# A two-block transformer on one core: the second block's two layer norms are computed in another order

## The diff under test

For each norm, the sums of the first four chunks give a shift near the mean (sum / 512). It is subtracted from all eight chunks as soon as chunk 4 is added; chunks 5 to 7 get it before their own product is added. Sums and squares are then taken of the shifted values as chunks come, and the variance is the mean of squares less the square of the mean. The scaled chunk becomes x * rstd - mean * rstd on VectorE; gain and offset go to one Identity activation on ScalarE, which also makes the high part. The MLP's first unit takes both of its tiles chunk by chunk, in two banks, in every group. Weight units 0 and 1 of the first group are split earlier. The groups that hold the extra steps stand outside the loops (TensorE: the last; ScalarE: the first; VectorE: first and last). The result is stored with features as rows from x itself, without transposes and copies, and the host transposes it.

```diff
 ...
+            for c in range(KC):
+                sp.wait_ge(x_ready, 2 * KC + c + 1)
+                sp.dma_start(out[128 * c:128 * c + 128, :], x[:, c, :]).then_inc(out_stored, 16)
+            sp.wait_ge(out_stored, 16 * KC)
 ...
-            for half, done in enumerate((left_done, right_done)):
-                for t in range(TC):
-                    sp.wait_ge(done, t + 1)
-                    sp.dma_start(out[0, t * 128:(t + 1) * 128, 512 * half:512 * half + 512],
-                                 out_rows[:, t, 512 * half:512 * half + 512]).then_inc(out_stored, 16)
-            sp.wait_ge(out_stored, 16 * 2 * TC)
 ...
+            def loop_hi(j):
+                act.wait_ge(acc_ready, TAIL0 + 4 * j + 4)
+                split_hi(loop_landed(0, j), j)
+            def norm_part(turn, gain, offset):
                 for c in range(KC):
-                    act.wait_ge(cent_ready, KC * turn + c + 1)
+                    if turn == 0 and c == 5:
+                        loop_hi(0)
+                    if c < 5:
+                        act.wait_ge(cent_ready, 5 * turn + c + 1)
+                    else:
+                        act.wait_ge(*added(turn, c))
                     act.activation(sq[:, c, :], x[:, c, :], ACT.Square).then_inc(sq_ready, 1)
+                if turn == 0:
+                    loop_hi(1)
                 act.wait_ge(var_ready, turn + 2)
                 act.activation(rstd[:], rstd[:], ACT.Sqrt).then_inc(std_ready, 1)
-            norm_part(0)
-            for c in range(KC):
-                act.wait_ge(x_ready, KC + c + 1)
-                act.activation(x_hi[:, c, :], x[:, c, :], ACT.Copy).then_inc(xhi_done, 1)
-            with act.Fori(0, 4) as g:
+                for c in range(KC):
+                    act.wait_ge(u_ready, KC * turn + c + 1)
+                    act.activation(x[:, c, :], x[:, c, :], ACT.Identity, scale=gain[:, c:c + 1],
+                                   bias=offset[:, c:c + 1]).then_inc(x_ready, 1)
+                    if turn == 0:
+                        act.wait_ge(x_ready, KC + c + 1)
+                        act.activation(x_hi[:, c, :], x[:, c, :], ACT.Copy).then_inc(xhi_done, 1)
 ...
+            def x_pair(turn, p):
+                dve.wait_ge(*added(turn, 2 * p + 1))
+                dve.tensor_tensor(pair_t[p], x[:, 2 * p, :], x[:, 2 * p + 1, :], ALU.add).then_inc(xp_ready, 1)
+            def statistics(turn, c):
+                if c in (1, 3):
+                    x_pair(turn, c // 2)
+                elif c == 4:
+                    dve.wait_ge(shift_ready, turn + 1)
+                    step(dve.tensor_scalar(shift_t, (bank[4], bank[0])[turn][:], 1.0 / 512, None, ALU.mult))
+                    dve.wait_ge(*added(turn, 4))
+                    for q in range(5):
+                        dve.tensor_tensor(x[:, q, :], x[:, q, :], shift_t, ALU.subtract).then_inc(cent_ready, 1)
+                    for q in range(5, KC):
+                        ins = dve.tensor_tensor(x[:, q, :], x[:, q, :], shift_t, ALU.subtract)
+                    step(ins)
+                elif c == 5:
+                    x_pair(turn, 2)
+                    square_pair(turn + 1, 0)
+                    square_pair(turn + 1, 1)
+                elif c == 6:
+                    square_pair(turn + 1, 2)
+                elif c == 7:
+                    x_pair(turn, 3)
+                    square_pair(turn + 1, 3)
+            def norm_part(turn):
+                dve.wait_ge(mean_ready, turn + 1)
+                step(dve.tensor_scalar(mean_t, (bank[4], bank[0])[turn][:], 1.0 / D, None, ALU.mult))
+                step(dve.tensor_tensor(mean_sq, mean_t, mean_t, ALU.mult))
+                step(dve.tensor_scalar(mean_sq, mean_sq, LN_EPS, None, ALU.subtract))
+                dve.wait_ge(ssq_ready, turn + 2)
+                dve.scalar_tensor_tensor(out=rstd[:], in0=(bank[5], bank[1])[turn][:], scalar=1.0 / D, in1=mean_sq,
+                                         op0=ALU.mult, op1=ALU.subtract).then_inc(var_ready, 1)
+                dve.wait_ge(std_ready, turn + 2)
+                step(dve.reciprocal(rstd[:], rstd[:]))
+                step(dve.tensor_tensor(mean_t, mean_t, rstd[:], ALU.mult))
+                for c in range(KC + 2):
+                    if c < KC:
+                        dve.tensor_tensor(x[:, c, :], x[:, c, :], rstd[:], ALU.mult).then_inc(scaled, 1)
+                    if 1 <= c <= KC:
+                        dve.wait_ge(scaled, KC * turn + c)
+                        dve.tensor_tensor(x[:, c - 1, :], x[:, c - 1, :], mean_t, ALU.subtract).then_inc(u_ready, 1)
+                    if turn == 0 and c >= 2:
+                        x_low(KC + c - 2)
             for t in range(TAIL0, TAIL0 + KC):
                 mixed(t)
-                if t % 2:
-                    dve.wait_ge(mix_used, t - OUT0 + 1)
-                    x_pair((t - TAIL0) // 2)
-            def norm_part(turn, gain, offset):
-                dve.wait_ge(mean_ready, turn + 1)
-                step(dve.tensor_scalar(mean_t, bank[4][:], 1.0 / D, None, ALU.mult))
-                for c in range(KC):
-                    dve.tensor_tensor(x[:, c, :], x[:, c, :], mean_t, ALU.subtract).then_inc(cent_ready, 1)
-                square_pairs(turn + 1)
-                dve.wait_ge(ssq_ready, turn + 2)
-                dve.tensor_scalar(rstd[:], bank[5][:], 1.0 / D, LN_EPS, ALU.mult, ALU.add).then_inc(var_ready, 1)
-                dve.wait_ge(std_ready, turn + 2)
-                step(dve.reciprocal(rstd[:], rstd[:]))
-                for c in range(KC):
-                    step(dve.scalar_tensor_tensor(out=x[:, c, :], in0=x[:, c, :], scalar=gain[:, c:c + 1],
-                                                  in1=rstd[:], op0=ALU.mult, op1=ALU.mult))
-                    dve.tensor_scalar(x[:, c, :], x[:, c, :], offset[:, c:c + 1], None, ALU.add)\
-                       .then_inc(x_ready, 1)
-                    if turn == 0 and c:
-                        x_low(KC + c - 1)
-            norm_part(0, vec["ln1_g"], vec["ln1_b"])
-            x_low(2 * KC - 1)
-            split_lo(loop_unit(0, 0), 0)
 ...
+                            if last:
+                                statistics(1, 2 * (j - 5) + k)
 ...
+            def shift_sums(turn):
+                for p in range(2):
+                    pe.wait_ge(xp_ready, 4 * turn + p + 1)
+                    ins = pe.matmul((bank[4], bank[0])[turn][:], ones[:], pair_t[p], start=(p == 0), stop=(p == 1))
+                ins.then_inc(shift_ready, 1)
+            def norm_sums(turn):
+                means, squares = (bank[4][:], bank[5][:]) if turn == 0 else (bank[0][:], bank[1][:])
+                pe.wait_ge(cent_ready, 5 * turn + 1)
+                pe.wait_ge(xp_ready, 4 * turn + 3)
+                pe.matmul(means, ones[:], pair_t[2], start=True, stop=False)
+                for p in range(2):
+                    pe.wait_ge(pair_ready, 4 * turn + 4 + p + 1)
+                    pe.matmul(squares, ones[:], sq[:, 2 * p, :], start=(p == 0), stop=False)
+                pe.wait_ge(xp_ready, 4 * turn + 4)
+                pe.matmul(means, ones[:], pair_t[3], start=False, stop=True).then_inc(mean_ready, 1)
+                for p in range(2, 4):
+                    pe.wait_ge(pair_ready, 4 * turn + 4 + p + 1)
+                    ins = pe.matmul(squares, ones[:], sq[:, 2 * p, :], start=False, stop=(p == 3))
+                ins.then_inc(ssq_ready, 1)
 ...
+                if t == TAIL0 + 4:
+                    shift_sums(0)
+            norm_sums(0)
+            def group(g, last=False):
                 for j in range(8):
                     pe.wait_ge(lo_done, RAWC + loop_unit(g, j) + 1)
+                    if j == 0:
+                        for c in range(KC):
+                            pe.wait_ge(xlo_done, KC + c + 1)
+                            for k in range(2):
+                                ins = by_features(bank[k][:], 0, k, x_hi, x_lo, None, (c,))
+                                if c == KC - 1:
+                                    ins.then_inc(hid_ready, 1)
+                        continue
 ...
+                        if last and j == 6 and k == 0:
+                            shift_sums(1)
+            with pe.Fori(0, 3) as g:
+                group(g)
+            group(3, last=True)
+            norm_sums(1)
 ...
-    out = nc.dram_tensor("out_dram", (1, SEQ, D), F32, kind="ExternalOutput").ap()
+    out = nc.dram_tensor("out_dram", (D, SEQ), F32, kind="ExternalOutput").ap()
     build_program(nc, args, out)
     r = run_bass_kernel_spmd(nc, [arrays], core_ids=[0])
-    return r.results[0]["out_dram"]
+    return np.ascontiguousarray(r.results[0]["out_dram"].T).reshape(1, SEQ, D)
```

More of the change, by code:

```diff
@@ L1545, in second_stage @@
         hid_t = [tile(1024 + 512 * i, 512) for i in range(2)]
-        mean_t = tile(2048, 512)
+        pair_t = [tile(512 * p, 512) for p in range(4)]
```

(77 more changed lines are left out.)

## The computation

```python
def layer_norm(x, g, b):
    mu = jnp.mean(xf, axis=-1, keepdims=True)
    var = jnp.mean(jnp.square(xf - mu), axis=-1, keepdims=True)
    return (xf - mu) * lax.rsqrt(var + LN_EPS) * g + b

def second_block(x, ...):
    mix = hybrid_mixer(x, w_in, b_f, pool_w, pool_scale, w_out)
    x = layer_norm(ALPHA * x + mix, ln1_g, ln1_b)
    hid = jnp.square(jax.nn.relu(x @ w_mlp1))              # 1024 -> 4096
    return layer_norm(ALPHA * x + hid @ w_mlp2, ln2_g, ln2_b)
```

## Where the time went without the edit

| what | value |
|---|---|
| time, median of 3 runs | 1829.99 us (1829.55 to 1833.05) |
| the profiled execution: time / span | 1829.61 us / 1827.9 us |
| busy over the span: PE, DVE, ACT | 1628.2, 1197.6, 846.0 us |
| 1393 to 1439 us (first norm): PE, DVE, ACT busy | 16.81, 32.59, 15.45 us of 46.00; granted clock 0.73 |
| 1439 to 1531 us (first MLP group): PE busy | 92.00 us of 92.00, 394 matmuls; granted clock 0.97 |
| 1790 to 1828 us (second norm): PE, DVE, ACT busy | 18.84, 27.00, 7.54 us of 38.00; granted clock 0.67 |
| start of the last add of a down result | 1790.09 us |
| start of the last matmul of the last of the eight tiles before the first norm | 1400.48 us |

### One profiled run, no edit

How to read it: one execution, slowest core, us unless ns; L and a number is a source line. 1 busy time by engine, 2 the same in 40 slices (tenths; PEclk the granted TensorE clock), 3 DMA queues, 4 the chain that set the end, 5 groups by cost and what they waited for, 6 DMA issues and landing times. The chain is left out here.

```text
span 1827.9 us, 21447 instructions
## 1 busy us (share of the span) xinstructions
PE 1628.2 (89%) x7752; PEld 1329.3 (73%) x7752; DVE 1197.6 (66%) x1432; ACT 846.0 (46%) x923; POOL 192.4 (11%) x173
## 2 busy tenths in 40 slices
PE   7999899989539999999999996378998599999995
PEld 4789677768438888888888885256865488888883
DVE  7788776445269898898989886724464643443436
ACT  2422343352228878888887885313331332222321
POOL 0000000000011323233232332000000000000000
PEclk8999999989759999999999998589999799999997
DMA  8242344422049999999999995713110232323201
GB/s 308 87 143 82 115 170 146 146 70 92 4 195 372 371 364 366 371 378 373 370 371 369 367 368 187 236 56 106 47 46 24 66 95 92 92 94 112 92 0 46
DMA packets 125157, 337.68 MB, mean 185 GB/s; under 512 B 15321, under 2 KB 83033, under 8 KB 99377
## 3 DMA queue, kind: packets, MB, share of 16 engines
q1 hardware_dynamic: 113826, 320.14, 48.9%
q0 software_dynamic: 11280, 16.86, 2.7%
HBM read 341.91 MB, written 20.99 MB: 199 GB/s over the span
## 5 line engine op out<-in xcount | busy, mean ns | idle before, releaser
L1352 DVE TENSOR_TENSOR moe_expert_lo<-moe_expert_raw,moe_expert_hi 128x2048 fp32r<-128x2048 f32 x130 | 295.0, 2290 | 61.2 <-ACT moe_expert_hi L1186 61.2
L1186 ACT ACTIVATE moe_expert_hi<-moe_expert_raw 128x2048 fp32r<-128x2048 f32 x130 | 245.9, 1919 | 27.1 <-PE moe_bank L1451 25.6
L1438 PE MATMUL moe_bank<-moe_expert_lo,moe_x_hi 128*128 128x512 f32 x528 | 209.6, 397 | 0.8 <-DVE moe_expert_lo L1364 0.8
L1440 PE MATMUL moe_bank<-moe_expert_hi,moe_x_hi 128*128 128x512 f32 x528 | 206.8, 392 | 0.0
L1439 PE MATMUL moe_bank<-moe_expert_hi,moe_x_lo 128*128 128x512 f32 x528 | 206.1, 390 | 0.0
L2103 PE MATMUL second_bank<-second_cx_lo,second_c_hi 128*128 128x512 f32 x352 | 141.4, 402 | 46.7 <-DVE second_c_lo L1859 32.1
L1734 ACT ACTIVATE second_c_hi<-second_c_raw 128x2048 fp32r<-128x2048 f32 x44 | 83.7, 1907 | 125.7 <-PE second_bank L2105 125.7
L749 PE MATMUL mixer_bank<-mixer_h_lo,mixer_w_hi 128*128 128x512 f32 x320 | 130.5, 408 | 11.5 <-DVE mixer_h_lo L533 11.4
L2104 PE MATMUL second_bank<-second_cx_hi,second_c_lo 128*128 128x512 f32 x352 | 139.7, 397 | 0.0
L1859 DVE TENSOR_TENSOR second_c_lo<-second_c_raw,second_c_hi 128x2048 fp32r<-128x2048 f32 x44 | 100.8, 2293 | 59.3 <-ACT second_c_hi L1734 59.0
L2105 PE MATMUL second_bank<-second_cx_hi,second_c_hi 128*128 128x512 f32 x352 | 139.4, 396 | 0.0
(11 more groups left out here) (363 smaller groups left out, 3263.1 us busy)
## 6 DMA issues: line engine op xcount, KB each, us to landing
moe_expert_raw<-in_w_exp_up_dram SPq DMA_DIRECT2D x68, 1024.0 KB, 7.4
moe_expert_raw<-in_w_exp_down_dram SPq DMA_DIRECT2D x64, 1024.0 KB, 7.1
moe_moe_tiles<-in_w_exp_gate_dram SPq DMA_DIRECT2D x33, 1024.0 KB, 7.0
moe_shared<-in_w_exp_gate_dram SPq DMA_DIRECT2D x33, 1024.0 KB, 7.1
second_c_raw<-in_w_mlp_dram SPq DMA_DIRECT2D x32, 1024.0 KB, 5.4
mixer_raw<-in_w_in_dram SPq DMA_DIRECT2D x18, 1024.0 KB, 5.1
mixer_raw<-in_w_mod_t_dram SPq DMA_DIRECT2D x16, 1024.0 KB, 4.9
second_c_raw<-in_w_in_dram SPq DMA_DIRECT2D x8, 1024.0 KB, 12.3
```

What stands on the lines that cost most here:

```text
L1186: act_e.activation(w_hi[q][:], raw[r], ACT.Copy).then_inc(hi_done, 1)
L1352: dve.tensor_tensor(w_lo[q][:], raw[r], w_hi[q][:].bitcast(F32), ALU.subtract)\
L1438: pe.matmul(out, x_hi[s][:, c, :], lo[:, k, :], start=(h == 0 and k == 0), stop=False)
L1440: ins = pe.matmul(out, x_hi[s][:, c, :], hi[:, k, :], start=False, stop=(h == 1 and k == 3))
```

## Timing with the edit

New time over old: 0.9831, so faster.

The changed kernel takes 1800.13 us (median of 4 runs, 1799.34 to 1801.07) against 1831.03 us for the kernel before in the same session: a ratio of 0.9831, 95% interval 0.9814 to 0.9848, so it is faster by 1.7%; that is clear of the noise, but less than the 2% below which two kernels count as the same here. The profiled execution's span falls from 1827.9 to 1797.7 us.

A forecast was written before the change was run, and what follows sets the result against it. Where the change acts, one dependent chain was taken to bound the kernel, with TensorE waiting for it. About 16 us from the first norm and 13 us from the last sum to 29 us: 1801 us, range 1795 to 1808.

The forecast's parts named there:

- The chance of 0.95 for faster: Whole kernel: faster 0.95, same 0.03, slower 0.02, beside a forecast of 1801 us.
- about 16 us gained: First norm: reciprocal near 1414, TensorE starting near 1422 chunk by chunk, first pair of tiles ending near 1436 instead of 1452.5.
- The shift's subtraction: First norm: subtracting the shift, 0.61 us a chunk, and the squares were to run under the last tiles.
- The slow products: First pair of tiles: before, the first 14 products took 0.43 us each; TensorE would spend them during the chunk-by-chunk start.
- about 13 us gained: Last norm: reciprocal from near 1798 to near 1801, then 17 operations of 0.61 us, Identity and store, ending near 1815.
- The strongest way to slower: First group: trickling chunks keep the low clock, 394 products x 0.2 us = 79 us lost, about 1880 us; slower 0.02.

## Looking back

### Why the prediction was right

The prediction was 1801 us, 29 us gained; measured were 1800.1 us, 30.9 us less than the kernel before by the medians and 30.0 us by the traces. The cause is that work which stood behind the last chunk was moved ahead of it, in two places. With the statistics of before put back alone the kernel took 1816.05 us, 15.9 us more than the changed kernel's 1800.13; with the first two weight units split after the norm again, alone, it took 1813.15 us, 13.0 us more. By the traces these are 15.0 and 11.9 us, so the two parts hold nearly all of the gain. That the sum came within 1 us is in part luck: the first norm gained 2.8 us more than forecast, the last norm 0.9 less, and 0.9 were lost between them. The chance of 0.95 for faster fits only if any gain clear of the noise counts: the forecast itself is a gain of 1.6%.

- **First norm, "about 16 us gained": right in mechanism, one term too small.** The traces give 18.8 us up to the last product of the first pair of tiles. The reciprocal was put near 1414 and came at 1411.80. Half of that is that VectorE's last pair sums ended at 1407.9, not 1409; the other half is that the steps from there to the reciprocal took 3.9 us, not 5. From the reciprocal to the start of the last low half the forecast had 19.5 us, and 19.6 were measured (VectorE's three operations a chunk, 3 x 0.61 us, are 1.83 us and not the 1.85 written; they took 1.80, against 1.78 before), so the pair of tiles ended earlier by about as much as the reciprocal had come earlier.

- **The shift's subtraction was forecast to run under the last tiles; in the first norm it did not run free.** VectorE fell behind TensorE: its last add started at 1405.87 instead of 1400.91, and the subtractions (4.9 us) and unit 0's low half (2.2 us) lie on the chain. With the split of the first two weight units put behind the norm again, the reciprocal came 2.2 us earlier, so VectorE's work sets its time. The 5.4 us gained up to the reciprocal are what is left after this. In the last norm the last add came as soon as TensorE had its product (1773.71).

- **The slow products were taken over wrongly, and by estimate it cost nothing.** The forecast had 14 of them and 6.0 us, as in the kernel before (1438.86 to 1444.89); the changed kernel had 9 and 3.9 us (1420.18 to 1424.08). Five slow products fewer are worth 1.0 us, yet the stretch from the first to the last product of the pair shrank by only 0.28 us, because TensorE waited for low halves of chunks at 1429.12 and at 1430.76. An estimate from these starts: with five more slow products those waits would fall away and the pair would end about 0.5 us later, still before unit 1's low half lets the next product start. The granted clock at the lower of its two levels, 1.2 GHz, gives 0.43 us a product, at 2.4 GHz 0.23 us, and how many products a stretch pays at the lower one differs: 14, 9, 12 with the tiles one after the other, 10 with the units split late. The Trainium skill, "TensorE: Matmul & The Clock Gate", Part 1, says of modelling "don't fit to a specific cold count"; these four counts agree.

- **What starts TensorE.** The kernel before already had waits chunk by chunk for its first tile, but they could do nothing: the wait for unit 0's low half, made last on VectorE, came first. It ended 22.9 us of idle time on TensorE, as the timeline of the kernel before shows:

```profile
1438.86 0.80 PE L2103 MATMUL second_bank<-second_cx_lo,second_c_hi 128*128 128x512 f32 x1 [22.86 <-DVE second_c_lo L1859]
```

With unit 0 split before the norm has ended, at a price of 2.2 us on VectorE's chain, the first product came 8.4 us after the reciprocal instead of 21.4. Taking two tiles for each chunk, without which the time was 1805.37 us, is the smaller part (3.9 us by the trace). With the units split late, the 48 products of the two tiles ran without a gap, so it can be worth that only because the split is early; no run undid both.

- **Last norm, "about 13 us gained": nearly right, 0.9 us too high.** From the last add to the end the traces give 37.8 us before and 24.0 after, 13.8 us less; the shift's sums ahead of it take back 1.7, so 12.1 remain. Nearly all of it is the statistics: 19.07 us from the last add to the reciprocal became 6.73 (forecast: some 6); the subtraction of the mean and a second round of sums no longer stand behind the last add.

- **Left out of the sum: the second unit.** The shorter norm uncovers a wait that had been hidden. Unit 1's low half is made behind x's last chunk, and TensorE waits 0.53 us for it; its first product starts 0.91 us after the one before instead of 0.23.

- **The strongest way to slower did not come.** The trickle of chunks (TensorE fed a chunk at a time, with pauses) was feared to hold the clock at its lower level through the first group. The granted clock was 0.93 of 2.4 GHz between 1422 and 1436, and 1.00 from 1436 to 1520 (stretch, length, busy PE, weight loads, DVE, ACT and POOL, granted clock, DMA share, GB/s):

```profile
1422.00:1436.00 14.00, 13.39 (x52) 9.95 (x51) 12.98 (x22) 10.64 (x17) 0.00 (x0) 0.93 0.04 7
1436.00:1520.00 84.00, 84.00 (x372) 69.54 (x372) 35.66 (x35) 21.87 (x20) 0.00 (x0) 1.00 0.35 112
```

Even with tile 0 alone trickling, at three products a chunk and with gaps between them, the products ran at 0.23 us from 1429.85 on.

- **Scale and offset on ScalarE bring no time by themselves.** VectorE still does two operations a chunk, because the exact mean is subtracted again after the shift: from the second reciprocal to its last operation it needs 13.84 us, 0.89 more than before; 0.73 of it is the one operation that multiplies the mean by the reciprocal. The Identity takes over gain and offset, whose place on VectorE that subtraction fills, and the last Identity ends 0.95 us behind VectorE's last operation. In the first norm ScalarE's Identity and copy also hold VectorE up, for 0.34 and 0.68 us before the low halves of the last two chunks:

```profile
1431.38 0.69 DVE L1916 TENSOR_TENSOR second_cx_lo<-x_mid,second_cx_hi 128x512 fp32r<-128x512 f32 x1 [0.68 <-ACT second_cx_hi L1841]
```

One Identity takes 0.81 us in the trace and a plain copy 0.63 us. The Trainium skill, "ScalarE: Activation LUTs", What ACT_TABLE_LOAD costs, prices an activation with immediate scale and bias at 186 ns + 0.833 ns an element and each column operand at about 93 ns more; for 512 elements that is an estimate of 0.80 us with two columns and 0.61 us with none, and the trace agrees.

- **The store by features.** The stretch behind VectorE's last operation fell from 5.79 to 3.42 us, 2.4 us gained. Putting the transposes, copies and row stores back gave 1805.91 us, 5.8 us more, but in that mixture all eight stores fell into one burst at the end and the transposes waited for the Identity, so it overstates the part.

What stays open: putting back one part at a time costs by trace 3.9 us (tiles one after the other), 11.9 (units split late), 15.0 (statistics of before) and 5.2 (store by rows), 36.0 us in all against 30.0. The overlap of the first two (3.9) and what the old store loses only beside the new scaling (2.8) would account for 6.7; no run undid two parts at once, so this stays argued.

### What to carry to other kernels

When an engine waits behind a chain, look at every wait that it has there, not only at the last: waits chunk by chunk gain nothing while a wait for something else, queued behind the chain, stands in front of them. Statistics over chunks that arrive one by one can be taken of values shifted by an early estimate, so that only the last chunk's share stays behind the last add; that was worth 15 us at two norms, net of eight extra subtractions at each. Such work beside the matmuls is free only while its engine keeps up: in the first norm it and the early split put the last add 5 us later. Where stages ahead differ by 1 to 2 us from run to run, cut the traces at a common event before comparing parts of 4 us.

### What the runs showed of the hardware

With the tiles one after the other, a stream of three products a chunk with idle gaps (0.10 to 0.16 us between chunks before the rise) still came to the higher clock: the products start 0.43 us apart up to 1429.06 and 0.23 us apart from 1429.85 on, and the granted clock was 0.67 between 1422 and 1434 on average and 1.00 between 1434 and 1440. And independent VectorE operations on two tensors of 128x512 in f32 start 0.60 us apart although each shows 0.69 us of duration (eight in a row took 4.90 us); where one waits for the one before, 0.73 us pass from start to start (1415.18 to 1415.91 in the changed kernel).
